# An encoder block on eight cores: the opening loads x tile by tile, waits on halves of a weight pair, runs two gates ahead of their ups and moves copies to VectorE

### What is the reference?

```
x = x + 0.5 * swiglu(rmsnorm(x, ffn1_norm), ffn1_w_gate, ffn1_w_up, ffn1_w_down)
h = rmsnorm(x, mix_norm)           # three attention branches, gates, output projection
x = x + merged @ w_out
x = x + 0.5 * swiglu(rmsnorm(x, ffn2_norm), ffn2_w_gate, ffn2_w_up, ffn2_w_down)
return rmsnorm(x, final_norm)

rmsnorm(x, g) = x * rsqrt(mean(x*x) + 1e-6) * g
swiglu(x, wg, wu, wd) = (silu(x @ wg) * (x @ wu)) @ wd      # wg, wu 1024 x 2816, wd 2816 x 1024
```

### What does the change do?

`SEMS` gets a semaphore for each of the tiles 0 to 11 and one for each half of a pair (`f1_wg0`, `f1_wu0`, ...). The rest of the diff, cut to its core:

```diff
-        def act_norm_first(e):
-            for t in range(4):
+        def act_norm_landing(e, t0):
+            for t in range(t0, t0 + 4):
                 e.wait_ge(sm[f"xa{t}"], 16)
                 square(e, 1, t)
-                if t:
-                    scaled(e, 1, t - 1, t)
                 inverse_root(e, 1, t, 1, t + 1)
-            scaled(e, 1, 3, 4)
+            e.wait_ge(sm["n1_hb"], t0 + 3)
+            scaled(e, 1, t0 + 3, t0 + 4)
+        def dve_norm_landing(e, t0):
+            def copy(t):
+                if t >= 2:
+                    e.wait_ge(sm["n1_tr"], t - 1)
+                e.tensor_scalar(out=hbs[t % 2], in0=xs[:, t, :], scalar1=rstd[:, t:t + 1], scalar2=None, op0=ALU.mult
+                                )._wait_ge(sm["n1_rstd"], t + 1).then_inc(sm["n1_hb"], 1)
+            for t in range(t0, t0 + 4):
+                if t < t0 + 3:
+                    copy(t)
+                if t > t0:
+                    dve_norm_tile(e, 1, t - 1, 0)
+            dve_norm_tile(e, 1, t0 + 3, 0)
...
+        FIRST_UNITS = ([(cl, n) for n in range(2) for cl in range(4)] + [(cl, n) for n in range(2) for cl in (4, 5)]
+                       + [(cl, n) for n in (2, 3) for cl in range(6)])
...
         def pool_ffn(e, s, wg_d, wu_d, wd_d):
             for gi, grp in enumerate(GROUPS):
                 for pi in grp:
+                    if s == 1 and pi == 2:
+                        e.wait_ge(sm["xa5"], 16)
                     pool_ffn_pair(e, s, wg_d, wu_d, pi)
+                if s == 1 and gi == 0:
+                    e.wait_ge(sm["xa9"], 16)
                 pool_ffn_down(e, s, wd_d, gi)
...
+                if s == 1 and gi == 0:
+                    for i0 in (0, 2):
+                        gate(0, i0)
+                        gate(0, i0 + 1)
+                        up(0, i0)
+                        up(0, i0 + 1)
+                    i0 = 4
+                for i in range(i0, 4 * ncg):
+                    gate(gi, i)
+                    up(gi, i)
...
         def act_ffn(e, s):
...
+                    if s == 1 and u == 3:
+                        e.activation(out=stat[:, 62:63], in_=epsb[:, 0:1], func=AF.Ln).then_inc(sm["setup"], 1)
+                        act_norm_landing(e, 4)
...
         def dve_ffn(e, s):
...
+                    if s == 1 and u == 3:
+                        dve_norm_landing(e, 4)
...
         def act(e):
             e.wait_ge(sm["eps"], 1)
-            act_norm_first(e)
+            e.activation(out=stat[:, 63:64], in_=epsb[:, 0:1], func=AF.Square).then_inc(sm["setup"], 1)
+            act_norm_landing(e, 0)
...
         def pool(e):
-            e.dma_start(out=identb[:], in_=ident_d[:, :]).then_inc(sm["ident"], 16)
+            e.wait_ge(sm["xa1"], 16)
             pool_ffn(e, 1, w1g, w1u, w1d)
```

More of the change, by code:

```diff
@@ L27 @@
 SEMS = (
-    ["xa0", "xa1", "xa2", "xa3", "x1", "x2", "x3", "par", "mwq", "ident", "mem", "wkv0", "wkv1", "nab0", "nab1", "wout", "gfin",
+    [f"xa{t}" for t in range(12)] + ["x3", "par", "mwq", "ident", "idb", "mem", "wkv0", "wkv1", "nab0", "nab1", "wout", "gfin",
      "wsl0", "wsl1", "wb0", "wb1", "wg0", "wg1", "out0", "out1", "out2", "out3", "eps", "setup"]
     + [f"n{s}_{k}" for s in (1, 2, 3, 4) for k in ("ss", "ln", "rstd", "hb", "tr", "hT", "ob")]
-    + [f"f{s}_{k}" for s in (1, 2) for k in ("w0", "w1", "w2", "wd0", "wd1", "gate", "up", "silu", "glu", "down", "x")]
+    + [f"f{s}_{k}" for s in (1, 2) for k in ("wg0", "wg1", "wg2", "wu0", "wu1", "wu2", "wd0", "wd1", "gate", "up", "silu", "glu", "down", "x")]
     + [f"m_{k}" for k in ("ss", "ln", "rstd", "nb", "tr", "nT", "k", "mk", "vp", "mv", "one",
@@ L354, in ffn_units, with first_done @@
             return [(cl, n) for cl in range(ncg) for n in range(4)]
+        def first_done(s, n):
+            return max(i for i, u in enumerate(ffn_units(s, 0)) if u[1] == n) + 1
         def units_before(gi):
@@ new lines, in gate @@
+            def gate(gi, i):
+                grp, (cl, n), u = GROUPS[gi], ffn_units(s, gi)[i], units_before(gi) + i
+                pi, cc = grp[cl // 2], cl % 2
+                sl = pi % 3
+                if n == 0 and cc == 0:
+                    e.wait_ge(sm[f"f{s}_wg{sl}"], 16 * (pi // 3 + 1))
+                if u == 0 and s == 2:
+                    e.wait_ge(sm["wo_x"], 32)
+                if gi == 0 and cl == 0:
+                    e.wait_ge(sm[f"n{1 if s == 1 else 3}_hT"], 4 * n + 4)
+                if u >= 2:
+                    e.wait_ge(sm[f"f{s}_silu"], u - 1)
+                for k in range(KD):
+                    ins = e.matmul(bk(u % 2), lhsT=wgs[s][sl][:, k, cc * 128:(cc + 1) * 128],
+                                   rhs=hT[:, k, n * 512:(n + 1) * 512], start=(k == 0), stop=(k == KD - 1))
+                ins.then_inc(sm[f"f{s}_gate"], 1)
+                if s == 1 and u in (11, 17):
+                    pe_norm_tile(e, 1, 10 if u == 11 else 14)
+                    pe_norm_tile(e, 1, 11 if u == 11 else 15)
@@ new lines, in up @@
+            def up(gi, i):
+                grp, (cl, n), u = GROUPS[gi], ffn_units(s, gi)[i], units_before(gi) + i
+                pi, cc = grp[cl // 2], cl % 2
+                sl = pi % 3
+                if n == 0 and cc == 0:
+                    e.wait_ge(sm[f"f{s}_wu{sl}"], 16 * (pi // 3 + 1))
+                if u >= 2:
+                    e.wait_ge(sm[f"f{s}_glu"], u - 1)
+                for k in range(KD):
+                    ins = e.matmul(bk(2 + u % 2), lhsT=wus[s][sl][:, k, cc * 128:(cc + 1) * 128],
+                                   rhs=hT[:, k, n * 512:(n + 1) * 512], start=(k == 0), stop=(k == KD - 1))
+                ins.then_inc(sm[f"f{s}_up"], 1)
+                if s == 1 and u == 3:
+                    for t in range(4, 8):
+                        pe_norm_tile(e, 1, t)
+                if s == 1 and u in (10, 16):
+                    pe_norm_tile(e, 1, 8 if u == 10 else 12)
+                    pe_norm_tile(e, 1, 9 if u == 10 else 13)
+                if s == 2 and gi == 0 and n == 0 and cl < 4:
+                    pe_norm_tile(e, 3, 12 + cl)
@@ L440, in act_ffn @@
             for gi in range(4):
-                for i, (cl, n) in enumerate(ffn_units(gi)):
+                for i, (cl, n) in enumerate(ffn_units(s, gi)):
                     u = units_before(gi) + i
@@ L457, in dve_ffn @@
                 ncg = 2 * len(GROUPS[gi])
-                for i, (cl, n) in enumerate(ffn_units(gi)):
+                for i, (cl, n) in enumerate(ffn_units(s, gi)):
                     u = units_before(gi) + i
-                    if s == 1 and gi == 0 and n < 3 and cl == 5:
-                        for t in range(4 * n + 4, 4 * n + 8):
+                    if s == 1 and u in (11, 17):
+                        for t in range(8 if u == 11 else 12, 12 if u == 11 else 16):
                             dve_norm_tile(e, 1, t, 0)
@@ L504, in dve_mem_norm @@
             if i == 0:
+                e.wait_ge(sm["par"], 32)
                 e.tensor_tensor(out=lamp[:, 0:64], in0=par[:, 56:120], in1=par[:, 120:184], op=ALU.mult
@@ L1373, in dve @@
             e.memset(epsb[:], EPS).then_inc(sm["eps"], 1)
+            e.tensor_copy(out=identb[:], in_=identf)._wait_ge(sm["ident"], 16).then_inc(sm["idb"], 1)
             e.wait_ge(sm["par"], 16)
-            for t in range(4):
-                dve_norm_tile(e, 1, t, 0)
+            dve_norm_landing(e, 0)
             dve_ffn(e, 1)
```

100 lines of the change are left out of this document (41 added, 59 removed).

### What does the profiler show before the change?

The page is one execution under the profiler, slowest core; times in us unless marked ns, Lnnn a source line. Parts: engine busy times, 40 slices in busy tenths (PEclk is TensorE's granted clock), DMA queues, the critical chain, the costliest instruction groups (busy, mean ns, idle before and its releaser), DMA issues.

```text
span 1864.9 us, 28862 instructions; the slowest of 8 cores (1862.0 to 1864.9 us)
## 1 busy us (share of the span) xinstructions
PE 1786.2 (96%) x11712; PEld 920.7 (49%) x11712; DVE 789.1 (42%) x1314; ACT 721.6 (39%) x996; POOL 136.8 (7%) x165
## 2 busy tenths in 40 slices
PE   4899999999999999999999999999999999999998
PEld 2444434444554455544666666654454444444443
DVE  1334241432743256655454544445553242414228
ACT  5430101021753266642477777862362101010115
POOL 1010000000010110024000000002100100000000
PEclk9899999999999999999999999999999999999999
DMA  9442233412152433055010201007601513234004
GB/s 203 107 58 33 27 54 46 57 23 24 24 52 23 46 35 48 6 52 49 9 18 2 18 2 18 1 1 85 80 16 31 73 18 37 43 46 57 1 1 181
DMA packets 128479, 79.48 MB, mean 43 GB/s; under 512 B 68768, under 2 KB 116160, under 8 KB 128352
## 3 DMA queue, kind: packets, MB, share of 16 engines
q0 software_dynamic: 123328, 59.06, 27.1%
q1 hardware_dynamic: 5024, 18.58, 2.9%
HBM read 128.28 MB, written 8.39 MB: 73 GB/s over the span
## 4 chain that ended last, share of the span: by engine, by line
PE 90%; DVE 3%; ACT 3%; DMA 2%; issue 1%; POOL 0%; DVEq 0%; ACTq 0%; POOLq 0%
PE P L432 16%; PE B L404 15%; PE P L700 9%; PE P L413 8%; PE B L413 8%; PE B L1127 6%; PE B L711 4%; PE P L1111 4%; PE B L849 3%; DMA R<-ffn_w_up 2%; PE P L1325 2%; PE B L845 2%; PE B L585 1%; PE B L1062 1%; PE B L1071 1%; PE B L882 1%
## 5 line engine op out<-in xcount | busy, mean ns | idle before, releaser
L445 ACT ACTIVATE R<-B 128x512 f32<-128x512 f32 x176 | 105.1, 597 | 697.8 <-PE B L404 697.7
L404 PE MATMUL B<-hT,R 128*128 128x512 bf16 x1408 | 337.6, 383 | 13.5 <-DMA R<-ffn_w_up 11.4
L432 PE MATMUL P<-R 128*128 128x512 bf16 x1408 | 313.0, 379 | 1.0 <-DVE xs L478 0.3
L1202 ACT ACTIVATE R<-P 128x1024 bf16<-128x1024 f32 x256 | 255.1, 1024 | 89.9 <-PE P L1111 45.6
L404 PEld LDWEIGHTS B<-hT,R 128*128 128x128 bf16 x1408 | 137.9, 98 | 181.8 <-issue 21.0
L478 DVE SCALAR_TENSOR_TENSOR xs<-P,xs 128x512 f32<-128x512 f32 x256 | 176.9, 691 | 112.8 <-PE P L432 112.1
L432 PEld LDWEIGHTS P<-R 128*128 128x128 bf16 x1408 | 132.1, 97 | 175.5 <-issue 28.9
L700 PE MATMUL P<-hT,R 128*128 128x512 bf16 x768 | 181.8, 381 | 0.0
L1127 PE MATMUL B<-R 128*128 128x129 bf16 x2048 | 163.3, 221 | 10.4 <-DVE R L1237 8.2
L464 DVE TENSOR_TENSOR R<-B,R 128x512 bf16<-128x512 f32 x88 | 60.9, 692 | 256.1 <-PE B L413 248.7
L413 PE MATMUL B<-hT,R 128*128 128x512 bf16 x704 | 168.6, 383 | 0.0
(11 more groups left out here) (157 smaller groups left out, 1678.2 us busy)
## 6 DMA issues: line engine op xcount, KB each, us to landing
R<-ffn_w_gate POOLq DMA_DIRECT2D x22, 512.0 KB, 9.4
R<-ffn_w_up POOLq DMA_DIRECT2D x22, 512.0 KB, 12.1
R<-ffn_w_down POOLq DMA_DIRECT2D x6, 1536.0 KB, 20.0
y<-R SPq DMA_DIRECT2D x16, 512.0 KB, 2.7
R<-w_in POOLq DMA_DIRECT2D x28, 256.0 KB, 8.1
xs<-x SPq DMA_DIRECT2D x3, 2048.0 KB, 16.5
R<-w_gate POOLq DMA_DIRECT2D x24, 256.0 KB, 5.0
R<-nab POOLq DMA_DIRECT2D x4, 768.0 KB, 8.6
```

What stands on the lines that cost most here:

```text
L404: ins = e.matmul(pg, lhsT=wgs[s][sl][:, k, cc * 128:(cc + 1) * 128], rhs=hT[:, k, n * 512:(n + 1) * 512], start=(k == 0), stop=(k == KD - 1))
L432: ins = e.matmul(bk(4 + d % 2), lhsT=actT[:, c, t * 128:(t + 1) * 128], rhs=wds[gi % 2][:, c, j * 512:(j + 1) * 512], start=(c == 0), stop ...
L445: e.activation(out=sgs[u % 2], in_=bk(u % 2), func=AF.Silu)._wait_ge(sm[f"f{s}_gate"], u + 1).then_inc(sm[f"f{s}_silu"], 1)
L1202: e.activation(out=dE[U % 3], in_=pairs[U % 2][:, :], func=AF.Exp, bias=-SLOPES[blk // 4] * 512.0 * abs(kt // 4 - blk % 4))._wait_ge(sm["d ...
```

### How fast was the old version?

| what | value |
|---|---|
| median of 3 runs (lowest to highest) | 1865.89 us (1865.65 to 1867.03) |
| profiled execution: time, span of the slowest core (core 3) | 1866.58 us, 1864.9 us |
| span of the other cores | 1862.0 to 1864.7 us |
| PE busy, DVE, ACT, POOL | 1786.2 us (96%), 789.1 (42%), 721.6 (39%), 136.8 (7%) |
| DMA, mean over the span | 43 GB/s; 203 and 107 GB/s in the first two of 40 slices |
| chain that ended last | PE 90%, DVE 3%, ACT 3%, DMA 2%, issue 1% |

### What happened to the run time?

New time over old: 0.9959, so close to no change.

| what | before | after |
|---|---|---|
| median (20 runs each) | 1866.0 us | 1859.8 us |
| ratio, 95% interval | | 0.9959 (0.9946 to 0.9973) |
| profiled execution: time, span of its slowest core | 1866.58, 1864.9 us | 1860.37, 1858.8 us (core 0) |
| first down-projection on that core | 130.74 us | 121.54 us |
| the span behind it on that core | 1734.2 us | 1737.3 us |

The kernel is faster by a third of a percent: the medians and the profiled executions both differ by 6.2 us, and the interval of the ratio leaves out 1. The ratio itself, 0.41% or 7.6 us, is the larger because it counts one execution of 1891.04 us before. Forecast were 1856 us and a range of 1852.5 to 1861.5; the time lies in the range, 3.8 us above the forecast.

A forecast was written before the change was run, and what follows sets the result against it. DMA was taken to bound the opening, with PE waiting for up halves; the first down-projection moves from 130.74 to 120.6, gaining 10.1 us: 1866.58 to 1856.5, less 0.7 for the median, 1855.8, rounded to 1856; range 1852.5 to 1861.5.

The forecast's parts named there:

- the sum: Opening up to the first down-projection: 43.3 + 69.0 + 2.6 + 5.7 = 120.6 against 130.74, a gain of 10.1 us.
- late landings: Rival, opening: x7 lands at 41.7, 3.8 us later (1859.6), or up 1 at 33.6, 2.4 us later; 18%.
- u4 to u23: Opening after block 1's norm: twenty units 69.0 us, cold start 2.6, norms of blocks 2 and 3 5.7.
- remainder of the span: Everything behind the first down-projection: unedited, so it should stay at 1734.2 us.
- ACT and not DVE ends the norm: Sign against the prediction at block 1's norm, where DVE's 7.6 us were to bring u4 to 43.3.
- Held-up weights: Rival, opening: DVE copies of x0 to x2 delay POOL's weight issues, u0 to u3 2.2 us later, 1858.0; 13%.
- The late start costs less: Rival, opening: x3 lands at 11.6, gate half at 16.4, u0 starts 1.4 us earlier, 1854.4; 9%.
- Starved up 1: Rival, opening: x4 beside up 1 delays its landing to 44.7 instead of 30.0, 1869.4, slower than before; 5%.
- The chance for an early end: Not named so in the prediction; its only rival faster than the forecast has the opening earlier, 1854.4, at 9%.

The follow-up runs named there:

- shifted old kernel: Kernel before the change plus 21 unused matmuls (4.5 us of work) ahead of the first down-projection; median 1871.6 us.
- version with all copies on DVE: Changed kernel with POOL waiting for x0 instead of x1 and the fourth copy of both landing norms also on DVE; 1859.2 us, ratio 0.9959 against before.

### Why was the prediction right, and where it was not?

Its reading of the bound was right: the opening was limited by DMA, the waits for up halves went away, and one wait for block 1's norm took their place. The size was not: the kernel gained 6.2 us where the sum has 10.1. The time lies outside the forecast's own range of 1853.5 to 1858.5, and in the stated one because that was widened for late landings in the opening. Those did not come; what made up most of the miss was something else, so that the stated range holds it is partly luck. Step by step, with core 0 after:

| step | predicted | measured |
|---|---|---|
| x0, x1, x3 land (means) | 5.3, 7.9, 12.4 | 5.2, 8.2, 11.7 |
| first gate | 18.4, by DMA | 18.70, by DMA |
| gate 1, up 1, x7 land (means) | 25.2, 30.0, 36.2 | 25.0, 27.8, 34.8 |
| u2 starts, u3 through | 27.7, 34.6 | 27.4, 34.4 |
| ACT reaches x7 | 38.1 | 38.3 |
| u4 starts | 43.3 | 43.84 |
| u4 to u23 | 77.3 | 77.7 |
| first down-projection | 120.6 | 121.54 |
| remainder of the span | 1734.2 | 1737.3 |
| profiled execution | 1856.5 | 1860.37 |

**The step that failed** is the remainder: "nothing is edited, and the remainder of the span [...] should stay". It grew by 3.1 us of the total miss of 3.9 (0.9 is the opening, and the time around the span shrank by 0.1). That an unedited stretch keeps its time was taken for granted. The shifted old kernel shows that it does not: its time depends on when it comes, through the clock at 675 us behind the opening (1.4 us more on the mean of the cores). On core 0, which set the profiled time, the 3.1 us are the other loss: a transfer that had landed at best 2 us and at worst 0 us before it was needed now comes up to 2.8 us late. The prediction names this itself among what would make it wrong, but gave it no term and no rival.

**A second step failed without a price.** DVE was to end block 1's norm, with 7.6 us of work behind the product at 35.5; "ACT and not DVE ends the norm" was to count as wrong, and ACT does. From the prediction's own numbers ACT's path was 38.1 + 1.63 + 1.15 + 1.19 + 1.22 + 0.15 = 43.4, against 43.3 for DVE: two paths of one length, of which only one was written out. In the trace DVE's multiplies start 0.4 to 0.5 us earlier than its sum has them, and it is idle for 0.95 us at the end, until the transposes of ACT's copy are there. The version with all copies on DVE confirms it: from u0 to u4 it is 0.4 us faster.

**The rivals.** *Held-up weights:* the mechanism exists, its 2.2 us do not. *Late landings:* they did not come in the changed kernel, but with pair 2 in the queue x7 lands at 42.0 and u4 starts at 47.8, where the rival had 41.7 and 47.1. The prediction's note against it, that pair 2 is held back, was the reason. *The late start costs less:* half of it, x3 at 11.7, with no effect, since the gate half set the start. *Starved up 1:* no; it landed at 27.8, 2.2 us before its estimate.

**What was not sized.** The chance for an early end and the sum treat the change as a whole. Undoing one part each costs 4.1 (copies), 4.0 (wait for x5), 3.0 (wait for x1) and 1.5 us (pairing). Together that is 12.6, over the gain of the whole, 6.8 to 8.5 us in the means of the opening, so the parts lean on one another. The new order is not among them: without the wait for x5 it is slower than the old order, and with it no run compares the two.

**Open:** what decides on which core the clock falls, and why the transfer's time spreads more after than before.

### What carries over to other kernels?

Release early the engine that starts the next chain: the pairing of gates paid because ACT came free sooner, more than by the DMA wait that it hides. Where two queues share the DMA engines, hold back what is due later, and test the order and the wait together. And before an edit of a few microseconds is priced by its own stretch, look downstream for transfers without slack and for stretches in which PE is idle in parts: a shift alone cost the old kernel 1.4 us on the mean here, and the changed one lost 1.8 us on the mean and 3.1 on the slowest core.

### What did the hardware show that was not expected?

- The same instructions with the same gaps got a granted clock of 1.00 or 0.79 over 16 us, depending on when they came. 4.5 us of work ahead of an otherwise untouched program changed it from 2 of 16 cores to 6 of 8.
- A DVE copy and the issue of a POOL DMA beside it lengthen one another: on some cores the copy, from 0.75 to 1.17 us, on others the issue, from 1.02 to 1.34 us. The landing of the transfer did not move (17.7 and 17.8 us).
- Issuing 1 MB of weights beside 2 MB of x delayed the last tile of x by 7.2 us (34.8 to 42.0), though POOL's queue moves little beside SP's; the weights' own gate half came only 1.2 us sooner (38.9 instead of 40.1).
